# Delta-rule scan: transposed copy of the inverse by VectorE block transposes instead of TensorE products

### What does this kernel compute?

```python
def _rwkv_scan(state, ins, emit):
    ...
    def step(S, inp):
        w_t, k_t, v_t, kk_t, a_t = inp[:5]
        sa = jnp.einsum('bhvk,bhk->bhv', S, kk_t)
        S = (S * w_t[:, :, None, :] - sa[..., None] * (kk_t * a_t)[:, :, None, :]
             + v_t[..., None] * k_t[:, :, None, :])
        y = jnp.einsum('bhvk,bhk->bhv', S, inp[5]) if emit else None
        return S, y
    state, ys = lax.scan(step, state, xs)
```

### Which lines change?

In phase n of levels 1 to 4 the TensorE products for slot 1 are left out. VectorE's masked copy now writes slot 0 alone (128x256), signals, waits for its own signal, and then fills slot 1 from slot 0 by three transposes in blocks of 32x32: one of 128x128 for direction 0 and two of 64x128 for direction 1, whose chunks change halves. In these levels the blocks of the inverse are at most 32 wide. Each group then has 18 evacuation signals a step where it had 14, and the waits on them are renumbered.

```diff
-    PRODS, EVACS = 15, 14
+    PRODS, EVACS = 15, 18
...
-                                sp.wait_ge(evac[m], k * (2 * EVACS) + (b * EVACS + 12))
+                                sp.wait_ge(evac[m], k * (2 * EVACS) + (b * EVACS + 16))
...
                         if done + lev > 1:
-                            pe.wait_ge(evac[g], done + 2 * (lev - 1))
+                            pe.wait_ge(evac[g], done + 3 * (lev - 1))
...
                     elif w == "n":
-                        pe.wait_ge(evac[g], done + 2 * lev - 1)
+                        pe.wait_ge(evac[g], done + 3 * lev - 2)
                         for h in range(2):
-                            if lev < LV - 1:
-                                for u in range(2):
-                                    for t in CHUNKS:
-                                        z, at = rows_of(u, t), 2 * P + 3 * P * u + h * HD
-                                        mm(flat[t, at:at + HD], wt[z, u, 0, HEADS[h]], tk[z, K_Z, u, HEADS[h]])
                             for u in range(2):
                                 for z in CHUNKS:
                                     at = 3 * P * u + h * HD
                                     last = mm(flat[z, at:at + HD], tk[z, K_Z, u, HEADS[h]], wt[z, u, 0, HEADS[h]])
...
                     if w == "n":
                         dve.wait_ge(prod[g], made + 2 * lev)
-                        ways = slice(0, 2 if lev < LV - 1 else 1)
-                        made_of = lv[:, lev, :, ways, :].bitcast(mybir.dt.uint32)
-                        new = d[:].rearrange("p b t -> p (b t)")[:, 0:6 * P].rearrange("p (u a t) -> p u a t", u=2, a=3)[:, :, 0::2, :]
-                        nc.vector.copy_predicated(W[b][g][:, :, ways, :], made_of, new[:, :, ways, :]).then_inc(evac[g], 1)
+                        w0, d0 = W[b][g], d[:].rearrange("p b t -> p (b t)")[:, 0:6 * P].rearrange("p (u a t) -> p u a t", u=2, a=3)
+                        nc.vector.copy_predicated(w0[:, :, 0, :], lv[:, lev, :, 0, :].bitcast(mybir.dt.uint32), d0[:, :, 0, :]).then_inc(evac[g], 1)
+                        if lev < LV - 1:
+                            dve.wait_ge(evac[g], k * (2 * EVACS) + b * EVACS + 3 * lev - 1)
+                            nc.vector.transpose(w0[:, 0, 1, :], w0[:, 0, 0, :])
+                            for t in CHUNKS:
+                                last = nc.vector.transpose(w0[t, 1, 1, :], w0[other(t), 1, 0, :])
+                            last.then_inc(evac[g], 1)
```

More of the change, by code:

```diff
@@ L1667, in phase @@
                     elif w == "x":
-                        pe.wait_ge(evac[g], done + 10)
+                        pe.wait_ge(evac[g], done + 14)
                         for h in range(2):
@@ L1675, in phase @@
                         x12 = X12[g]
-                        pe.wait_ge(evac[g], done + 11)
+                        pe.wait_ge(evac[g], done + 15)
                         for u in range(2):
@@ L1702, in phase @@
                         n = 0 if w == "f" else 1
-                        pe.wait_ge(evac[g], done + 12 + n)
+                        pe.wait_ge(evac[g], done + 16 + n)
                         for u in range(2):
```

### Where does the old version spend its time?

One profiled execution on the slowest core, in us unless ns is written; L12 is line 12 of the kernel. 1 busy time (PEld: TensorE's weight loads), 2 busy tenths in 40 slices (PEclk: granted clock), 3 DMA queues, 4 the chain that ended last, 5 costly groups with the idle time before them and its releaser, 6 DMA issues. The chain is left out here.

```text
span 5648.3 us, 123211 instructions
## 1 busy us (share of the span) xinstructions
PE 4959.2 (88%) x53121; PEld 3808.5 (67%) x53121; DVE 3389.7 (60%) x5239; ACT 1862.1 (33%) x3105; POOL 1317.1 (23%) x1186
## 2 busy tenths in 40 slices
PE   4799999788886885779999659999897999979989
PEld 1588888677776874667888424444486888766667
DVE  4246656344455885676992568888755000258877
ACT  2234444333334541224111324444413000126642
POOL 2201111222220000233000027677635211000012
PEclk7899999899998998889999879999998999979999
DMA  6334434221212104653231520000165211220135
GB/s 221 120 121 156 154 138 155 99 68 54 71 54 79 51 20 147 204 155 105 106 112 67 202 64 21 18 18 16 60 207 146 71 72 70 104 94 33 41 122 161
DMA packets 446664, 561.71 MB, mean 99 GB/s; under 512 B 82782, under 2 KB 337770, under 8 KB 434106
## 3 DMA queue, kind: packets, MB, share of 16 engines
q1 hardware_dynamic: 376060, 365.75, 21.0%
q10 hardware_dynamic: 54766, 130.88, 6.1%
q0 software_dynamic: 15312, 57.45, 2.6%
HBM read 350.86 MB, written 203.12 MB: 98 GB/s over the span
## 5 line engine op out<-in xcount | busy, mean ns | idle before, releaser
L164 PE MATMUL p_bank<-p_hT_high,p_w_high 128*128 128x512 f32 (+1 forms) x2744 | 1036.9, 378 | 8.1 <-PEq L37 7.7
L166 PE MATMUL p_bank<-p_hT_high,p_w_low 128*128 128x512 f32 (+1 forms) x2744 | 1029.1, 375 | 0.0
L165 PE MATMUL p_bank<-p_hT_low,p_w_high 128*128 128x512 f32 (+1 forms) x2744 | 1028.9, 375 | 0.0
L164 PEld LDWEIGHTS p_bank<-p_hT_high,p_w_high 128*128 128x128 f32 x2744 | 517.1, 188 | 109.7 <-issue 17.5
L166 PEld LDWEIGHTS p_bank<-p_hT_high,p_w_low 128*128 128x128 f32 x2744 | 516.9, 188 | 93.8
L165 PEld LDWEIGHTS p_bank<-p_hT_low,p_w_high 128*128 128x128 f32 x2744 | 517.0, 188 | 91.5
L3006 POOL TENSOR_TENSOR at_acc<-at_acc,at_p 128x512 f32<-128x512 f32 x256 | 414.6, 1620 | 124.8 <-ACT at_p L2942 102.2
L2942 ACT ACTIVATE at_p<-at_sc 128x1024 f32<-128x1024 f32 (+1 forms) x296 | 284.4, 1012 | 379.4 <-PE at_sc L2833 362.3
L3048 DVE TENSOR_REDUCE at_mx<-at_mb 128x2 f32<-128x1024 f32 (+1 forms) x280 | 342.1, 1222 | 51.4 <-PE at_mb L2844 51.2
L164 PE MATMUL o_bank<-o_w_high,o_m_high 128*128 128x512 f32 x800 | 314.4, 393 | 65.9 <-POOL o_m_low L158 65.9
L1607 PE MATMUL rsc_db<-rsc_W,rsc_TK 64*64 64x64 f32 x8640 | 298.5, 223 | 31.1 <-issue 29.7
(11 more groups left out here) (432 smaller groups left out, 10053.0 us busy)
## 6 DMA issues: line engine op xcount, KB each, us to landing
pT<-p_o ACTq DMA_DIRECT2D x128, 256.0 KB, 2.1
rwkv_chunks<-p_arr POOLq DMA_DIRECT2D x54, 512.0 KB, 5.4
o_z<-pT SPq DMA_DIRECT2D x50, 512.0 KB, 5.6
o_y<-y SPq DMA_DIRECT2D x50, 512.0 KB, 6.6
pT<-p_eo ACTq DMA_DIRECT2D x96, 256.0 KB, 2.0
rsc_X<-rwkv_chunks SPq DMA_DIRECT2D x54, 320.0 KB, 3.1
x<-o_o ACTq DMA_DIRECT2D x32, 512.0 KB, 2.8
o_x<-x SPq DMA_DIRECT2D x32, 512.0 KB, 4.6
```

What stands on the lines that cost most here:

```text
L164: nc.tensor.matmul(out, lhs[0], rhs[0], start=start, stop=False)
L165: nc.tensor.matmul(out, lhs[0], rhs[1], start=False, stop=False)
L166: return nc.tensor.matmul(out, lhs[1], rhs[0], start=False, stop=stop)
```

### How fast was the old version?

| what | value |
|---|---|
| time, median of 3 runs (lowest to highest) | 5650.27 us (5645.52 to 5653.03) |
| the profiled execution's own time | 5650.12 us |
| its span in the profile | 5648.3 us |
| the scan, from its first start of steps to its end | 1050 to 1781 us of the span |
| TensorE matmul (PE) busy, whole span | 4959.2 us (88%) |
| VectorE (DVE) busy, whole span | 3389.7 us (60%) |
| ScalarE (ACT) busy, whole span | 1862.1 us (33%) |
| granted TensorE clock, mean | 0.943 |

### What was predicted before the run?

The prediction took the scan to become VectorE-bound, about 5.95 us a pass against about 5.0: 0.9 us more, 65 us over 72 passes, with TensorE's saved 81 us not counting. It forecast 5712 us, range 5645 to 5790.

### Did it help?

Slower: a run takes 1.9% more time than it did.

| what | before | after |
|---|---|---|
| time, median | 5649.92 us (4 runs, 5645.52 to 5653.03) | 5756.19 us (4 runs, 5754.21 to 5772.56) |
| ratio after/before, 95% interval | | 1.0192 (1.018 to 1.0203) |
| span of the profiled execution | 5648.3 us | 5770.8 us |
| first load of the stage behind the scan | 1784.1 us | 1903.0 us |

The kernel became 106 us slower, 1.9%. In the profiled executions the next stage starts 118.9 us later and the span is 122.5 us longer, so practically all of it lies in the scan. (The profiled execution after was the slowest of its four, 16 us above their median, so sums from its profile come out somewhat larger than the 106 us.)

A forecast was written before the change was run, and what follows sets the result against it.

The forecast's parts named there:

- the ring: In a scan pass, VectorE's three groups, z products, gram products, mask, then the first group again: about 5.95 us against about 5.0.
- TensorE sets the pace before: In the scan before the change TensorE is the limit; the removed 3,456 records are 1.13 us a pass, 81 us in all.
- The saved products lie off the new ring: In the scan's passes the limit turns from TensorE to VectorE, so the 81 us of TensorE time saved do not count.
- A group costs about 1.25 us on VectorE: Masked copy 0.434 us, wait on its own signal, three transposes at 0.22 to 0.29 each; three groups in a row 3.75 us.
- The rest of the ring: After VectorE's three groups in a pass: z products 0.38 us, gram products about 0.75, mask 0.82, two handovers some 0.25.
- The sum: About 5.95 us a pass against about 5.0: 0.9 more, 65 us over 72 passes; 5712 us predicted, range 5645 to 5790.
- The strongest way to the other side: Pipelined VectorE transposes of only 0.12 us: group 0.85 us, pass 4.75, about 5625 us; faster by over 0.2% had chance 0.16.

### Why was the prediction right on the ring, and what it mis-sized?

**Main cause of the outcome.** The kernel became slower by 106 us (5649.92 to 5756.19) because VectorE's three transposes of 0.31 us a group now stand on the path of every pass (one level of one step; 72 of them have transposes, three groups each). Without the transposes, all else of the change kept (so that slot 1 stays as the first level made it), the kernel took 5571.88 us, 85 us less than the kernel before on the same chip (5656.98) and 184 less than with them. The TensorE products that they replaced don't stand on that path: computed again beside the transposes they added nothing (5758.43 us).

**TensorE sets the pace before.** The prediction had TensorE as the limit of each pass and the removed products at 81 us of its time. Right. TensorE was busy 85% of the middle 500 us of the scan, its matmuls of the product tile were preceded by 68.5 us of idle time in its own issue, and it waited under 3 us in all for VectorE's write of the inverse. With the products gone and no transposes in their place, the gain was 85 us. That this is so near to 81 is in part luck: of the 79 us that left the 72 passes, 52 were TensorE's busy time (321.8 to 269.4 us) and 27 its idle time in issue (34.1 to 7.5), and the sum had counted the first kind alone, at 23.5 ns a record.

**The saved products lie off the new ring.** The prediction said that the round of a pass would go through VectorE's three groups, then TensorE's z products of the last group and the gram products, then VectorE's mask of the grams, and that the 81 us saved would not count in it. Right. When the changed kernel computes the products again without using them, it takes 5758.43 us, the same as the 5756.19 without them within the intervals, and its passes at full clock take 6.39 us against 6.41. The reason is in the order of phases: the last group's z products can't start before its transposes end, the gram products stand behind them, and the mask of the grams stands ahead of the next level's first masked copy. TensorE's n products run beside VectorE's groups.

**A group costs about 1.25 us on VectorE.** This term of the sum (one masked copy of 128x256, the wait and three transposes) was mis-sized: it is 1.46 to 1.47 us from one group's start to the next. A transpose had been put at 0.22 to 0.29 us from a row of 0.291 us for an addition of the same 128 elements a lane; it takes 0.306 us with 64 lanes and 0.311 with 128. The wait on its own signal costs little: the first transpose starts 0.47 us after the start of a copy of 0.43. Three groups, to the end of the last transpose, take 4.35 us where 3.75 were forecast: 0.6 us a pass, 43 us over 72 passes. The Trainium skill, "VectorE: DVE Perf Modes", section "The three transpose paths", states 311 ns for a VectorE transpose of 128x128 in bf16, in blocks of 32x32 alone. The 128x128 transposes here are float32 and take 311 to 317 ns; no run here has bf16.

**The rest of the ring.** The prediction added 0.38 us of z products, 0.75 of grams, 0.82 of mask and 0.25 of handovers, 2.2 us. At full clock it is 1.14 us of waiting and 0.74 from the start of the mask to the start of the copy in passes with the narrow mask (128x640), and 1.27 and 0.87 in those with the wide one (128x768), 2.06 us on average over the 26 passes at full clock: 0.14 a pass too much was forecast. The matmuls of the grams start under those of z, and the copy starts before the mask has ended.

**The clock was not foreseen.** The prediction put nothing for it. In the scan TensorE's granted clock was 1.00 before and 0.88 after: it alternated between 2.4 and 1.2 GHz. TensorE was after the change busy in 75% of the time, with idle pieces of up to 1.0 us in which it waited for the transposes. Three passes in a row show the price (columns: busy us of PE, PEld, DVE, ACT, POOL, then granted clock, DMA share, GB/s):

```profile
1457.72:1464.66 6.94, 5.50 (x128) 4.91 (x127) 4.92 (x14) 1.70 (x4) 1.66 (x3) 0.75 0.01 2
1464.66:1471.99 7.33, 5.88 (x140) 5.30 (x137) 4.98 (x14) 1.70 (x4) 2.11 (x4) 0.73 0.01 2
1471.99:1478.22 6.23, 4.16 (x122) 3.44 (x119) 4.84 (x15) 1.70 (x4) 1.65 (x3) 0.95 0.01 3
```

VectorE's part is nearly the same in all three. The first and the third hold the same VectorE instructions, and the first is 0.71 us longer, at a clock of 0.75 against 0.95 (the second has the wide mask, which costs 0.26 us more at full clock too). Passes at full clock take 6.41 us on average and the mean of all 72 is 6.69, so the clock is worth about 0.27 us x 72, about 20 us, an estimate from one profile. The run with the products computed again had the clock at 0.96 and passes shorter by 11 us in its profile, with a median that doesn't differ; so this share stays roughly known. The clock isn't the main loss: at full clock the passes of the changed kernel are still 1.33 us longer than the 5.08 us before. Nor do fewer matmuls alone lower it: without the transposes it was back at 0.99 with as few matmuls. What brings it down beyond that isn't shown.

**The sum.** 5712 us was forecast, with a range of 5645 to 5790, and 5756.19 measured. (The forecast's own terms, 65 us on 5650, give 5715.) In a pass 0.95 us more were forecast, 5.95 for 5.0, and 1.60 were measured, 6.69 for 5.08. The difference is 0.60 for VectorE's groups and 0.27 for the clock, less 0.14 for the rest of the ring and 0.08 because a pass before took 5.08 us and not 5.0. So the largest part of the miss is the transposes' price, the next is the clock.

**The strongest way to the other side.** It asked for a group of 0.85 us by transposes of 0.12 us each, a length that no row of the kernel before has, and gave 5625 us. Its sum was sound: with one transpose of 128x256 a group (the exchange of halves left out, so that direction 1 gets its transposed copy in the wrong halves), a group took 0.84 us and the kernel 5612.27 us, 45 us faster than before. What failed is its condition, as three instructions don't get there: each has its fixed part. From 0.311 us at 128 elements and 0.445 at 256, 128 elements cost 0.134 us and the fixed part is about 0.18, an estimate from these two; and the 64-lane transposes cost as much as one of 128 lanes. Of the 0.62 us between the two groups, 0.49 is the transposes' own time (0.93 to 0.445). Most of the rest is overlap: the next copy starts 0.08 us before the one large transpose has ended, but 0.04 us after the end of the last small one.

### What carries over to other kernels?

When work is moved from one engine to another, write down the ring that every round goes through, with each engine's instructions in order, and add up the receiving engine's part for all groups that stand in a row; the giving engine's saving counts only up to the next longest ring. Short VectorE instructions are paid by number: here three transposes cost 0.93 us where one that moves as many elements costs 0.45, and that alone decides between 106 us slower and 45 us faster. The 45 us are a bound and not a kernel, as that one transpose leaves out the exchange of halves. And look at TensorE's granted clock after such a change: here it fell from 1.00 to 0.88 in the scan while TensorE waited for VectorE in short pieces, which lengthened just the matmuls that were still on the ring.

### What did the runs show of the hardware?

- A VectorE transpose in 32x32 blocks of float32 took 0.306 us for 64x128, 0.311 us for 128x128 and 0.445 us for 128x256: the time goes with the elements of a lane, on top of a fixed part, and half the lanes save nothing.
- Independent VectorE instructions of one kind back to back overlap: three masked copies of 0.44 us took 1.10 to 1.15 us in a row.
- VectorE transposes and masked copies: the next copy started 0.08 us before a 128x256 transpose had ended, and 0.04 us after the end of a 64x128 one.
- TensorE idled in its own issue before (68.5 us in the matmul rows of the product tile in the scan) and less after the change (22.5 us), though not in proportion to the matmuls: 30.6 us without transposes.
